# A transformer layer with a routed mixture of experts on one core: the output projection in rounded parts, and the first two experts' preparation in another order

## The chip, the core and the metric

The kernel runs on one core of a Trainium2 chip. The metric is device time in microseconds (us) of one launch. The engines are TensorE (PE, matrix products; its weight loads are PEld), VectorE (DVE), ScalarE (ACT), GpSimd (POOL) and SyncE (SP, which issues most transfers). They run side by side and meet at semaphores; each works off its own instructions in the order in which they are written.

## What is computed

One encoder layer for 512 tokens of 1024 channels, all in float32. Cut to what matters here:

```
h  = rmsnorm(x) * (1 + sc1) + sh1
y  = token_mixer(h)            # attention; ends in (g_a * y_a + g_b * y_b) @ w_o
x2 = x + gt1 * y
h2 = rmsnorm(x2) * (1 + sc2) + sh2
eidx, w = route(h2)            # sigmoid scores, 8 of 64 experts for each token
ffn = swiglu(h2, ws_gate, ws_up, ws_down)                       # shared expert
ffn += sum over chosen experts of w * swiglu(h2, we_gate[e], we_up[e], we_down[e])
out = rmsnorm(x2 + gt2 * ffn)
```

`w_o` is 1024 x 1024. Each expert has two 1024 x 256 matrices (gate, up) and one 256 x 1024 (down).

## The kernel before

**Two ways to multiply.** A float32 product of a 128 x 128 stationary and a 128 x 512 moving tile shows in the trace as two matmul records. Where it pays, the kernel instead splits both operands into a rounded high part (type fp32r, written by a cast on ACT) and the remainder (a subtraction on DVE or POOL, also fp32r), and adds three products: high by high, high by low, low by high. The input projection (line 1695) and the experts' gate and up products (`gate_up`, line 1983) work so; `w_pa`, `w_pb`, `w_o`, the router, the shared expert and the down products are float32.

**Output projection.** PE makes eight column blocks of the two branches' projections (lines 1853 and 1856), and DVE gates and adds each into `merged` (lines 1305 to 1310). PE then waits until all of `merged` is there (`dve_m`) and makes eight units: unit u is token tile n = u // 2, output half i = u % 2, each eight float32 products (line 1890). DVE scales each unit by `gt1`, adds it to `x2` (lines 1330, 1332), and after the second unit of a tile makes the tile's normalised rows `xs` (lines 1334 to 1341; ACT sums the squares, line 812, and takes the root, line 929). `h2_transposes(n)` (line 1871) turns them on PE, `h2_out(n)` copies the two halves out on ACT (line 920) and DVE (line 1317), and `router(n)` (line 1880) makes the scores. After the last tile, ACT takes the exponential of all scores (line 943) and DVE selects experts (lines 1352 to 1407).

**Around it.** SP loads `w_o` (4 MB) and x once more (2 MB into `x2`) as soon as the input projection is done; once `merged` is complete it loads the shared expert's gate and up and those of experts 0 and 1. ACT makes the high parts of experts 0 and 1 (`high_quarter`, line 935, eight casts) right after the last tile's root, ahead of its copy for the last tile's transposes. POOL makes expert 0's four low quarters and one of expert 1; DVE makes expert 1's other three (`low_quarter`, line 1486) just before the expert loop. `slots(e)` (line 1958) finds an expert's tokens, POOL gathers their rows (line 742), `rows(e)` turns them on PE (line 1969), ACT rounds them (line 954), DVE takes the remainders (line 1478).

**Expert loop.** `period(e)` on PE: transposes of expert e-1's activations, `rows(e+2)`, down products of e-1 (line 2003), `slots(e+4)`, `gate_up(e+1)`. Ahead of the loop stand:

```
            rows(0, 0, 16)
            slots(3, 3, 3)
            pe.wait_ge(dve_sh, 2)
            gate_up(0, 0, 0)
            overflow_places()
            rows(1, 1, 16)
            overflow_list()
```

Of the kernel before, what the change touches and what calls it, by code (L numbers as in the profile page):

```python
# [22 lines left out]
P = 128  # L23
D = 1024
# [78 lines left out]
C_OH, C_AT, C_ACT, C_XG, C_HTS = 26624, 27136, 31744, 33344, 37440  # L103
RING = 3
# [17 lines left out]
def build(nc, x, c, w_ada, b_ada, g_mix, w_in, b_gate, rpb, w_pa, w_pb, w_o, g_ffn, w_router, e_bias,  # L122
# [7 lines left out]
    with ExitStack() as ctx:  # L130
# [3 lines left out]
        def sem(name):  # L134
            return ctx.enter_context(nc.semaphore(name))
# [8 lines left out]
        def at(off, n):  # L144
            return arena[:, off:off + n]
# [38 lines left out]
        x2 = at(B_X, 4096).rearrange("p (n d) -> p n d", n=NT)  # L184
# [5 lines left out]
        a2row, sh2row = at(C_YSH, D), at(C_YSH + D, D)  # L190
# [6 lines left out]

        gu_full = [at(C_GU + 4096 * i, 4096) for i in range(RING)]
        gu_lo = [rounded(f"gu_lo_{i}", C_GU + 4096 * i, 4096) for i in range(RING)]
# [15 lines left out]
        pairs = [at(8192 * i, 8192).rearrange("p (q d) -> p q d", q=TOPK) for i in range(PBUF)]  # L215
# [94 lines left out]
        s_wo = sem("s_wo")  # L310
# [60 lines left out]
        dve_m = sem("dve_m")  # L371
        pe_wo = sem("pe_wo")
# [84 lines left out]
        def _(sp):  # L457
# [72 lines left out]
            sp.dma_start(wo, w_o[0].rearrange("(k p) f -> p k f", p=P)).then_inc(s_wo, 16)  # L530
            sp.dma_start(x2, xt).then_inc(s_xr, 16)
# [26 lines left out]
            sp.wait_ge(pe_y, KD)  # L558
            sp.wait_ge(dve_m, 3 * KD)
# [173 lines left out]


# [63 lines left out]
        def _(act):  # L798
# [118 lines left out]

            def h2_out(n):
                act.wait_ge(pe_h2, n + 1)
                act.copy(h2T[:, 0:4, P * n:P * n + P],  # L920
                         bank[0][:, :].rearrange("p (k t) -> p k t", k=4)).then_inc(act_h2, 1)

            for n in range(NT):
                if n:
                    h2_out(n - 1)
                act.wait_ge(dve_u, 4 * n + 4)
# [10 lines left out]
            for n in range(2):  # L937
                for q in range(QUARTERS):
                    high_quarter(n, n, n, q, 1)
# [4 lines left out]
                           scale=-1.0).then_inc(act_rt, 1)  # L944

# [72 lines left out]
        def _(dve):  # L1018
# [281 lines left out]

            for m in range(KD):
# [8 lines left out]
                dve.tensor_tensor(merged[:, m, :], t1, t2, ALU.add).then_inc(dve_m, 1)  # L1310

# [8 lines left out]
            for n in range(NT):  # L1320
                for i in range(2):
                    u = 2 * n + i
                    if n and i:
                        h2_out(n - 1)
                    dve.wait_ge(pe_wo, u + 1)
                    cut = slice(512 * i, 512 * i + 512)
                    ut = wo_tmp[:, cut]
                    if u >= 2:
                        dve.wait_ge(dve_u, 2 * u - 2)
                    dve.tensor_tensor(ut, bank[4 + u % 4][:, :], gt1[:, cut], ALU.mult).then_inc(dve_u, 1)  # L1330
                    dve.wait_ge(dve_u, 2 * u + 1)
                    dve.tensor_tensor(x2[:, n, cut], x2[:, n, cut], ut, ALU.add).then_inc(dve_u, 1)
# [8 lines left out]
                dve.tensor_tensor(xs[:, n, :], xs[:, n, :], sh2row, ALU.add).then_inc(dve_h2r, 1)  # L1341
            h2_out(NT - 1)
# [284 lines left out]
        def _(pe):  # L1627
# [232 lines left out]
            pe.wait_ge(dve_m, 3 * KD)  # L1860
            pe.wait_ge(s_wo, 16)
# [23 lines left out]
            for u in range(2 * NT):  # L1885
                n, i = u // 2, u % 2
                if u >= 4:
                    pe.wait_ge(dve_u, 2 * (u - 4) + 1)
                for k in range(KD):
                    mm = pe.matmul(bank[4 + u % 4][:, :], merged[:, k, P * n:P * n + P],  # L1890
                                   wo[:, k, 512 * i:512 * i + 512], start=(k == 0), stop=(k == KD - 1))
                mm.then_inc(pe_wo, 1)
                if n and i == 0:
                    h2_transposes(n - 1)
                if n and i == 1:
                    router(n - 1)
# [75 lines left out]
            def gate_up(n, s, b):  # L1972
# [8 lines left out]
                for j in range(KD):  # L1981
# [3 lines left out]
                mm.then_inc(pe_gu, 1)  # L1985
# [21 lines left out]
            def period(i, k):  # L2007
# [12 lines left out]
                gate_up(e + 1, (k + 1) % RING, (k + 1) % 2)  # L2020
# [91 lines left out]
```

## Time and profile before

| | us |
|---|---|
| median of 3 runs (lowest, highest) | 1326.81 (1325.97, 1329.70) |
| the profiled execution, its own time | 1327.71 |
| its span, first to last instruction | 1326.0 |
| PE busy in the span | 1246.4 |
| DVE, ACT, POOL busy | 787.0, 548.7, 481.9 |

The profiled execution lies 0.90 us above the median, and 1.7 us of it lie outside the span. The mean granted clock of TensorE is 0.975 of full speed. "Busy" counts overlapping records, so a busy PE is not PE at its peak; the chain of waits, followed back from the last instruction, says which work set the end.

### The profile page before, as it was taken

To read this page: it belongs to the slowest core of one execution; us is meant where nothing else is said; L and a number is where in the kernel's file an instruction comes from. 1 tells how busy PE (TensorE), PEld (TensorE's weight loads), DVE (VectorE), ACT (ScalarE), POOL (GpSimd) and SP (SyncE) were. 2 spreads that over 40 slices of the span, in tenths; PEclk is the share of its full clock that TensorE was granted. 3 is DMA by queue.
4 is the path that set the end of the run, shared out by engine and by line. 5 is a ranking of instruction groups with operands and counts; after the bars stand their busy time and mean duration, and the time that the engine had idled before them with its cause. 6 is when DMAs were issued, how large, how long until landed. Compare 5 with 4: busy or idle time off the path is not lost.

```text
span 1326.0 us, 16697 instructions
## 1 busy us (share of the span) xinstructions
PE 1246.4 (94%) x5462; PEld 876.8 (66%) x5463; DVE 787.0 (59%) x1497; ACT 548.7 (41%) x852; POOL 481.9 (36%) x326
## 2 busy tenths in 40 slices
PE   1899999999998999879999999999999999999995
PEld 1777788777776445557667776777677767776642
DVE  8536511433353424766777777777777777777437
ACT  3332222433332011225555555655655565555311
POOL 1233634224453000324444544454444544454200
PEclk9799999899999999879999999999999999999998
DMA  9766633113215250258999989998999999999478
GB/s 359 223 230 212 206 95 96 33 49 113 63 34 201 93 238 32 96 192 317 350 372 342 362 340 342 345 354 330 360 361 346 382 364 382 366 374 355 182 271 303
DMA packets 118096, 333.72 MB, mean 252 GB/s; under 512 B 18691, under 2 KB 67362, under 8 KB 89250
## 3 DMA queue, kind: packets, MB, share of 16 engines
q1 hardware_dynamic: 97936, 299.48, 61.4%
q0 software_dynamic: 19008, 33.60, 6.8%
q8 instruction: 27, 0.44, 0.1%
q10 hardware_dynamic: 1106, 0.05, 0.1%
q14 instruction: 19, 0.16, 0.0%
HBM read 328.82 MB, written 39.90 MB: 278 GB/s over the span
## 4 chain that ended last, share of the span: by engine, by line
PE 66%; DVE 5%; ACT 2%; POOL 1%; issue 1%; DMA 0%; DVEq 0%; ACTq 0%
PE bank L1983 28%; PE bank L2003 17%; PE bank L1969 4%; PE bank L1890 4%; PE bank L1695 2%; PE bank L1853 2%; PE bank L1901 1%; PE bank L1991 1%; PE bank L2080 1%; PE bank L1807 1%; PE bank L1856 1%; POOL w_lo L679 1%; ACT gu_hi L935 1%; PE bank L1880 1%; DVE arena L1607 1%
## 5 line engine op out<-in xcount | busy, mean ns | idle before, releaser
L935 ACT CAST gu_hi<-arena 128x1024 fp32r<-128x1024 f32 x264 | 263.0, 1050 | 0.0
L2003 PE MATMUL bank<-arena 128*128 128x512 f32 x528 | 238.5, 594 | 2.0 <-DVE arena L1498 2.0
L1486 DVE TENSOR_TENSOR gu_lo<-arena,gu_hi 128x1024 fp32r<-128x1024 f32 x195 | 232.9, 1223 | 0.4
L679 POOL TENSOR_TENSOR gu_lo<-arena,gu_hi 128x1024 fp32r<-128x1024 f32 x69 | 170.0, 2468 | 135.6 <-DVE arena L1341 122.4
L742 POOL DMA_INDIRECT arena<-xn_dram,idx_t x66 | 82.6, 1251 | 371.1 <-DVE idx_t L1473 336.1
L1983 PE MATMUL bank<-gu_hi,rows_h 128*128 128x512 f32 x528 | 214.1, 405 | 3.0 <-issue 3.0
L1983 PE MATMUL bank<-gu_hi,rows_l 128*128 128x512 f32 x528 | 207.9, 394 | 0.0
L1983 PE MATMUL bank<-gu_lo,rows_h 128*128 128x512 f32 x528 | 207.3, 393 | 0.0
L679 POOL TENSOR_TENSOR w_lo<-arena,w_hi 128x1024 fp32r<-128x1024 f32 x46 | 118.8, 2583 | 227.8 <-ACT w_hi L826 227.8
L2003 PEld LDWEIGHTS bank<-arena 128*128 128x128 f32 x528 | 95.3, 190 | 97.9 <-issue 94.7
L1695 PE MATMUL bank<-h_hi,w_hi 128*128 128x512 f32 x368 | 149.3, 406 | 2.9 <-POOL w_lo L679 2.7
L1695 PE MATMUL bank<-h_hi,w_lo 128*128 128x512 f32 x368 | 146.4, 398 | 0.0
L1695 PE MATMUL bank<-h_lo,w_hi 128*128 128x512 f32 x368 | 146.1, 397 | 0.0
L1498 DVE COPY arena<-bank 128x256 f32<-128x256 f32 x66 | 28.0, 424 | 147.8 <-PE bank L1991 147.8
L1983 PEld LDWEIGHTS bank<-gu_hi,rows_h 128*128 128x128 f32 x528 | 100.0, 189 | 22.5 <-issue 3.8
L1983 PEld LDWEIGHTS bank<-gu_hi,rows_l 128*128 128x128 f32 x528 | 100.0, 189 | 21.6
L1983 PEld LDWEIGHTS bank<-gu_lo,rows_h 128*128 128x128 f32 x528 | 100.2, 190 | 19.5 <-issue 0.7
L959 ACT ACTIVATE arena<-bank 128x256 f32<-128x256 f32 x66 | 25.3, 383 | 196.6 <-PE bank L1983 196.6
L826 ACT CAST w_hi<-arena 128x1024 fp32r<-128x1024 f32 x46 | 48.0, 1044 | 135.8 <-DMA arena<-in_w_in 135.8
L954 ACT CAST rows_h<-bank 128x512 fp32r<-128x512 f32 x132 | 70.9, 589 | 68.1 <-PE bank L1969 67.3
L1478 DVE TENSOR_TENSOR rows_l<-bank,rows_h 128x512 fp32r<-128x512 f32 x132 | 84.6, 682 | 1.4 <-ACT rows_h L954 1.4
L1695 PEld LDWEIGHTS bank<-h_hi,w_hi 128*128 128x128 f32 x368 | 69.8, 190 | 22.5 <-POOL w_lo L679 5.2
(276 smaller groups left out, 1651.2 us busy)
## 6 DMA issues: line engine op xcount, KB each, us to landing
arena<-in_we_gate SPq DMA_DIRECT2D x66, 1024.0 KB, 7.2
arena<-in_we_up SPq DMA_DIRECT2D x66, 1024.0 KB, 10.6
arena<-in_we_down SPq DMA_DIRECT2D x66, 1024.0 KB, 9.6
arena<-in_w_ada SPq DMA_DIRECT2D x24, 1024.0 KB, 6.9
arena<-in_w_in SPq DMA_DIRECT2D x46, 512.0 KB, 4.1
arena<-pair_dram SPq DMA_DIRECT2D x4, 2048.0 KB, 17.1
arena<-pair_dram SPq DMA_DIRECT2D x8, 1024.0 KB, 15.4
arena<-in_w_o SPq DMA_DIRECT2D x1, 4096.0 KB, 16.0
```

The source lines that it names most:

```text
L679: pool.tensor_tensor(lo, full, hi.bitcast(F32), ALU.subtract).then_inc(done, 1)
L742: pool.indirect_dma_start(xg[k], None, xn_dram, bass.IndirectOffsetOnAxis(ap=idx_t[:, k, :], axis=0), bounds_check=last_token, oob_is_err= ...
L826: act.copy(w_hi[u % WSLOTS], w_full[u % WSLOTS]).then_inc(act_whi, 1)
L935: act.copy(quarters(gu_hi[b])[:, :, q], quarters(gu_full[s])[:, :, q]).then_inc(act_ehi, 1)
L954: act.copy(rows_h[b][:, 4 * h:4 * h + 4, :], bank[h][:, :].rearrange("p (k s) -> p k s", k=4)).then_inc(act_ht, 1)
L1478: ins = dve.tensor_tensor(rows_l[b][:, 4 * h:4 * h + 4, :], bank[h][:, :].rearrange("p (k s) -> p k s", k=4), rows_h[b][:, 4 * h:4 * h + 4 ...
L1486: return dve.tensor_tensor(quarters(gu_lo[s])[:, :, q], quarters(gu_full[s])[:, :, q], quarters(gu_hi[b])[:, :, q].bitcast(F32), ALU.subtract)
L1695: mm = pe.matmul(ps_proj[u % 2][:, :], w[u % WSLOTS][:, P * k:P * k + P], h[:, k, :], start=(i == 0), stop=(i == 3 * KD - 1))
L1890: mm = pe.matmul(bank[4 + u % 4][:, :], merged[:, k, P * n:P * n + P], wo[:, k, 512 * i:512 * i + 512], start=(k == 0), stop=(k == KD - 1))
L1969: mm = pe.transpose(bank[k // 4][:, P * (k % 4):P * (k % 4) + P], src, ident[:])
L1983: mm = pe.matmul(bank[2 + b][:, :], h[b][:, j, :], w[:, :, j, :], start=(j == 0 and i == 0), stop=(j == KD - 1 and i == 2))
L2003: mm = pe.matmul(bank[4 + i][:, :], aT[b][:, j, :], wd[s][:, j, 512 * i:512 * i + 512], start=(j == 0), stop=(j == 1))
```

## The change

`w_o` and `merged` are split into rounded and low parts, and each product of the output projection becomes three (high by high, high by low, low by high). ACT makes the high parts: eight casts of `w_o`'s first half, then one of each `merged` block, then eight of `w_o`'s second half. POOL makes the sixteen low parts of `w_o`, DVE the eight of `merged`, each behind the next block's merging. The first unit's products wait block by block instead of for the whole.

`w_o` is loaded in two halves. `x2` moves to another place in SBUF, and its load is issued after the branch products. The ring of gate and up weights moves, so the loads of experts 0 and 1 wait for all eight units (`pe_wo`), ahead of the last tile's rows.

The units go in the order `WO_UNITS`, so tiles 0 and 1 are complete after units 2 and 3. The transposes and router products stand behind units 4 to 7. On ACT the high parts of experts 0 and 1 come after the exponential of the scores.

DVE makes expert 1's three low quarters between the one-hot tables of the first slots. On PE `gate_up(0)` is cut into two halves, with `overflow_places` and `rows(1)` between them, and `gate_up(1)` follows `overflow_list` instead of standing at the end of period 0. The shared down products stand at the end in both listings; these lines are not touched.

```diff
+GU_AT = [27648, 4096, 8192]
+X2_AT = 0
+H2_BEHIND = [5, 6, 7]
+WO_UNITS = [(0, 0), (1, 0), (0, 1), (1, 1), (2, 0), (2, 1), (3, 0), (3, 1)]
...
# SP
-            sp.dma_start(wo, w_o[0].rearrange("(k p) f -> p k f", p=P)).then_inc(s_wo, 16)
-            sp.dma_start(x2, xt).then_inc(s_xr, 16)
+            for i in range(2):
+                sp.dma_start(wo[:, :, 512 * i:512 * i + 512],
+                             w_o[0].rearrange("(k p) f -> p k f", p=P)[:, :, 512 * i:512 * i + 512]).then_inc(s_wo[i], 16)
...
             sp.wait_ge(pe_y, KD)
+            sp.dma_start(x2, xt).then_inc(s_xr, 16)
             sp.wait_ge(dve_m, 3 * KD)
...
-            w_gate_up(0, 0)
-            w_gate_up(1, 1)
             for n in range(NT):
+                if n == NT - 1:
+                    sp.wait_ge(pe_wo, 2 * NT)
+                    w_gate_up(0, 0)
+                    w_gate_up(1, 1)
                 sp.wait_ge(dve_h2r, n + 1)
...
# POOL
+            for i in range(2):
+                for k in range(KD):
+                    lo_part(wo_lo[:, k, 512 * i:512 * i + 512], wo[:, k, 512 * i:512 * i + 512], wo_hi[i][k],
+                            act_whi, UNITS + GATE_UNITS + KD * i + k + 1, pool_wlo)
...
# ACT
+            def wo_high(i):
+                act.wait_ge(s_wo[i], 16)
+                for k in range(KD):
+                    act.copy(wo_hi[i][k], wo[:, k, 512 * i:512 * i + 512]).then_inc(act_whi, 1)
+            wo_high(0)
+            for m in range(KD):
+                act.wait_ge(dve_m, 3 * m + 3)
+                act.copy(merged_hi[:, m, :], merged[:, m, :]).then_inc(act_mh, 1)
+            act.wait_ge(pe_y, KD)
+            wo_high(1)
...
-            for n in range(2):
-                for q in range(QUARTERS):
-                    high_quarter(n, n, n, q, 1)
             h2_out(NT - 1)
             act.wait_ge(pe_rt, 1)
             act.activation(score.rearrange("p n e -> p (n e)"), bank[2][:, 0:NT * NE], ACT.Exp,
                            scale=-1.0).then_inc(act_rt, 1)
+            act.wait_ge(dve_h2r, NT)
+            for n in range(2):
+                for q in range(QUARTERS):
+                    high_quarter(n, n, n, q, 1)
...
# DVE
+            def merged_low(m):
+                dve.wait_ge(act_mh, m + 1)
+                dve.tensor_tensor(merged_lo[:, m, :], merged[:, m, :], merged_hi[:, m, :].bitcast(F32),
+                                  ALU.subtract).then_inc(dve_ml, 1)
...
                 dve.tensor_tensor(merged[:, m, :], t1, t2, ALU.add).then_inc(dve_m, 1)
+                if m:
+                    merged_low(m - 1)
+            merged_low(KD - 1)
...
+            for u, (n, i) in enumerate(WO_UNITS):
+                if u in H2_BEHIND:
+                    h2_out(H2_BEHIND.index(u))
+                dve.wait_ge(pe_wo, u + 1)
...
+                if i:
+                    modulated(n)
...
             for e in range(2, AHEAD):
+                low_quarter(1, 1, 1, e - 2)
                 one_hot(e, e, e, None)
                 indices(e - 1, e - 1, (e - 1) % 2, e - 1, None)
+            low_quarter(1, 1, 1, 2).then_inc(dve_elo, 1)
             shared_activations(1)
...
-            for q in range(QUARTERS - 1):
-                ins = low_quarter(1, 1, 1, q)
-            ins.then_inc(dve_elo, 1)
...
# PE
-            pe.wait_ge(dve_m, 3 * KD)
-            pe.wait_ge(s_wo, 16)
...
+            for u, (n, i) in enumerate(WO_UNITS):
                 if u >= 4:
                     pe.wait_ge(dve_u, 2 * (u - 4) + 1)
                 for k in range(KD):
+                    if u == 0:
+                        pe.wait_ge(dve_ml, k + 1)
+                    if n == 0:
+                        pe.wait_ge(pool_wlo, UNITS + GATE_UNITS + KD * i + k + 1)
+                    token, cut = slice(P * n, P * n + P), slice(512 * i, 512 * i + 512)
+                    for part, (a, w) in enumerate(((merged_hi, wo_hi[i][k]), (merged_hi, wo_lo[:, k, cut]),
+                                                   (merged_lo, wo_hi[i][k]))):
+                        mm = pe.matmul(bank[4 + u % 4][:, :], a[:, k, token], w, start=(k == 0 and part == 0),
+                                       stop=(k == KD - 1 and part == 2))
                 mm.then_inc(pe_wo, 1)
+                if u == 5:
+                    router(0)
+                elif u == 6:
+                    router(1)
+                if u in (4, 5, 6):
+                    h2_transposes(u - 4)
+                if u == 7:
+                    router(2)
...
-                gate_up(e + 1, (k + 1) % RING, (k + 1) % 2)
+                if not first:
+                    gate_up(e + 1, (k + 1) % RING, (k + 1) % 2)
...
-            gate_up(0, 0, 0)
+            gate_up(0, 0, 0, 0, KD // 2)
             overflow_places()
             rows(1, 1, 16)
+            gate_up(0, 0, 0, KD // 2, KD)
             overflow_list()
+            gate_up(1, 1, 1)
```

## Rows read from the trace of the kernel before

**Rows 1.** Busy time and instructions by engine, TensorE clock, DMA share, GB/s, three stretches.

```profile
464.00:530.00 66.00, 65.04 (x206) 33.41 (x207) 23.49 (x45) 8.73 (x17) 0.00 (x0) 1.00 0.34 135
...
560.00:603.00 43.00, 35.17 (x159) 23.38 (x157) 27.14 (x60) 11.23 (x17) 7.94 (x6) 0.84 0.50 182
...
700.00:1200.00 500.00, 500.00 (x2247) 354.50 (x2247) 370.81 (x637) 290.20 (x392) 230.84 (x147) 1.00 0.94 357
```

**Rows 2.** Chain of waits that ended last, in order of time: start us, us, what.

```profile
495.58 6.92 PE bank L1890 x16
...
529.72 7.56 ACT gu_hi L935 x8
...
574.57 7.31 PE bank L1983 x24
585.60 3.50 DVE gu_lo L1486 x3
590.81 7.71 PE bank L1983 x24
599.65 3.44 PE bank L2003 x8
603.16 5.57 PE bank L1983 x24
```

**Rows 3.** Timeline of PE, 460 to 541 us: start, us, instruction, idle before it.

```profile
460.01 1.88 PE L1856 MATMUL bank<-arena 128*128 128x512 f32 x4
464.00 20.87 PE L1890 MATMUL bank<-arena 128*128 128x512 f32 x48 [2.11 <-DVE arena L1310]
485.82 1.16 PE L1871 MATMUL bank<-ident,arena 128*128 128x128 f32 x8 [0.96 <-DVE arena L1341]
...
510.09 1.89 PE L1880 MATMUL bank<-arena 128*128 128x64 f32 x16
...
528.23 5.38 PE L1901 MATMUL bank<-arena 128*128 128x384 f32 x16
533.44 1.10 PE L1871 MATMUL bank<-ident,arena 128*128 128x128 f32 x8
537.82 3.67 PE L1880 MATMUL bank<-arena 128*128 128x64 f32 x16 [3.27 <-ACT arena L920]
```

**Rows 4.** Timeline of DVE, 461 to 602 us.

```profile
461.93 0.69 DVE L1305 SCALAR_TENSOR_TENSOR arena<-arena,bank 128x512 f32<-128x512 f32 x1 [3.14 <-PE bank L1856]
...
526.70 0.69 DVE L1330 TENSOR_TENSOR arena<-bank,gt 128x512 f32<-128x512 f32 x1 [5.73 <-PE bank L1890]
...
532.11 1.22 DVE L1341 TENSOR_TENSOR arena<-arena 128x1024 f32<-128x1024 f32 x1
534.59 0.69 DVE L1317 COPY arena<-bank 128x512 f32<-128x512 f32 x1 [1.25 <-PE bank L1871]
...
600.52 1.28 DVE L1478 TENSOR_TENSOR rows_l<-bank,rows_h 128x512 fp32r<-128x512 f32 x2
```

**Rows 5.** Timeline of ACT, 541 to 601 us.

```profile
541.53 0.38 ACT L943 ACTIVATE arena<-bank 128x256 f32<-128x256 f32 x1 [2.46 <-PE bank L1880]
...
599.68 1.07 ACT L954 CAST rows_h<-bank 128x512 fp32r<-128x512 f32 x2 [0.74 <-PE bank L1969]
```

**Rows 6.** Timeline of POOL, 533 to 546 us.

```profile
533.42 11.67 POOL L679 TENSOR_TENSOR gu_lo<-arena,gu_hi 128x1024 fp32r<-128x1024 f32 x5 [122.41 <-DVE arena L1341]
```

**Rows 7.** Costliest groups: line, engine, operation, tiles, count, busy, mean ns, idle before.

```profile
L1983 PE MATMUL bank<-gu_hi,rows_l 128*128 128x512 f32 x528 | 207.9, 394 | 0.0
...
L679 POOL TENSOR_TENSOR w_lo<-arena,w_hi 128x1024 fp32r<-128x1024 f32 x46 | 118.8, 2583 | 227.8 <-ACT w_hi L826 227.8
```

**Rows 8.** DMA issues, 400 to 640 us: count, KB each, median us to landing.

```profile
arena<-in_we_up SPq DMA_DIRECT2D x8, 1024.0 KB, 10.8
...
arena<-in_w_o SPq DMA_DIRECT2D x1, 4096.0 KB, 16.0
```

**Rows 9.** Busy PE, its granted clock, DMA share and GB/s, one stretch.

```profile
590.50:595.00 4.50, 4.45 (x14) 0.50 0.00 2
```

More of the change, by code:

```diff
@@ L103 @@
 C_OH, C_AT, C_ACT, C_XG, C_HTS = 26624, 27136, 31744, 33344, 37440
+GU_AT = [27648, 4096, 8192]
+X2_AT = 0
+MERGED_HI = 27648
+WO_HI = [[31744, 32256, 32768, 14336, 14848, 42560, 43072, 44640], [4096 + 512 * k for k in range(8)]]
+H2_BEHIND = [5, 6, 7]
+WO_UNITS = [(0, 0), (1, 0), (0, 1), (1, 1), (2, 0), (2, 1), (3, 0), (3, 1)]
 RING = 3
@@ L183, in build @@
         wo = at(B_WO, 8192).rearrange("p (k f) -> p k f", k=KD)
-        x2 = at(B_X, 4096).rearrange("p (n d) -> p n d", n=NT)
+        x2 = at(X2_AT, 4096).rearrange("p (n d) -> p n d", n=NT)
+        merged_hi = rounded("merged_hi", MERGED_HI, 4096).rearrange("p (k t) -> p k t", k=KD)
+        merged_lo = rounded("merged_lo", A_HT, 4096).rearrange("p (k t) -> p k t", k=KD)
+        wo_lo = rounded("wo_lo", B_WO, 8192).rearrange("p (k f) -> p k f", k=KD)
+        wo_hi = [[rounded(f"wo_hi_{i}_{k}", WO_HI[i][k], 512) for k in range(KD)] for i in range(2)]
         xs = at(C_XS, 4096).rearrange("p (n d) -> p n d", n=NT)
@@ L196, in by_row @@
             return v.rearrange("p (a k f) -> p a k f", a=2, k=KD)
-        gu_full = [at(C_GU + 4096 * i, 4096) for i in range(RING)]
-        gu_lo = [rounded(f"gu_lo_{i}", C_GU + 4096 * i, 4096) for i in range(RING)]
+        gu_full = [at(GU_AT[i], 4096) for i in range(RING)]
+        gu_lo = [rounded(f"gu_lo_{i}", GU_AT[i], 4096) for i in range(RING)]
         gu_hi = [rounded(f"gu_hi_{i}", C_HI + 4096 * i, 4096) for i in range(2)]
@@ L214, in build @@
                   for i in range(2)]
-        pairs = [at(8192 * i, 8192).rearrange("p (q d) -> p q d", q=TOPK) for i in range(PBUF)]
+        pairs = [at(4096 + 8192 * i, 8192).rearrange("p (q d) -> p q d", q=TOPK) for i in range(PBUF)]
         fin = at(C_XG, 4096).rearrange("p (n d) -> p n d", n=NT)
@@ L309, in build @@
         s_wpb = sem("s_wpb")
-        s_wo = sem("s_wo")
+        s_wo = [sem(f"s_wo_{i}") for i in range(2)]
         s_xr = sem("s_xr")
@@ L923, in _ @@
             for n in range(NT):
-                if n:
-                    h2_out(n - 1)
-                act.wait_ge(dve_u, 4 * n + 4)
+                if n == 2:
+                    h2_out(0)
+                elif n == 3:
+                    h2_out(1)
+                    h2_out(2)
+                act.wait_ge(dve_u, 2 * WO_UNITS.index((n, 1)) + 2)
                 sum_squares(x2[:, n, :], xs[:, n, :], n, act_ss)
@@ L1318, in h2_out, with modulated @@
                                 bank[1][:, :].rearrange("p (k t) -> p k t", k=4)).then_inc(dve_h2, 1)
[L1320 to L1332, printed above, removed]
+            def modulated(n):
                 dve.wait_ge(act_ss, NT + n + 1)
@@ L1341, in _ @@
                 dve.tensor_tensor(xs[:, n, :], xs[:, n, :], sh2row, ALU.add).then_inc(dve_h2r, 1)
+            for u, (n, i) in enumerate(WO_UNITS):
+                if u in H2_BEHIND:
+                    h2_out(H2_BEHIND.index(u))
+                dve.wait_ge(pe_wo, u + 1)
+                cut = slice(512 * i, 512 * i + 512)
+                ut = wo_tmp[:, 512 * (u % 2):512 * (u % 2) + 512]
+                if u >= 2:
+                    dve.wait_ge(dve_u, 2 * u - 2)
+                dve.tensor_tensor(ut, bank[4 + u % 4][:, :], gt1[:, cut], ALU.mult).then_inc(dve_u, 1)
+                dve.wait_ge(dve_u, 2 * u + 1)
+                dve.tensor_tensor(x2[:, n, cut], x2[:, n, cut], ut, ALU.add).then_inc(dve_u, 1)
+                if i:
+                    modulated(n)
             h2_out(NT - 1)
@@ L1970, in rows, with gate_up @@
                 mm.then_inc(pe_ht, 1)
-            def gate_up(n, s, b):
+            def gate_up(n, s, b, j0=0, j1=KD):
                 pe.wait_ge(dve_ht, n + 1)
@@ L1980, in gate_up @@
                 hi, lo = by_row(gu_hi[b]), by_row(gu_lo[s])
-                for j in range(KD):
+                for j in range(j0, j1):
                     for i, (h, w) in enumerate(((rows_h, hi), (rows_h, lo), (rows_l, hi))):
```

15 lines of the change are left out of this document (5 added, 10 removed).

## The prediction, made before the changed kernel was run

> **What bounds the kernel now.** I read the busy time by stretches first. From 700 to 1200 us PE is busy in all 500 us at the full granted clock, while DVE, ACT and POOL have room: the expert loop is bound by its products, and the diff leaves its instructions as they are. From 464 to 530 us (output projection) PE is busy in 65 of 66 us at full clock, and POOL does nothing at all. From 560 to 603 us (the way into the loop) PE is busy in 35 of 43 us, and its clock averages 0.84 [rows 1]. So the change can move the end by what it takes out of 460 to 605 us and no more; what is gained there passes undiminished through a loop that waits for PE alone.
>
> Next the chain of waits, to see what sets the end in that stretch. It runs through the float32 products of the output projection, 6.92 us a unit; then through ACT's eight casts for experts 0 and 1, which have nothing to do with the scores and yet stand on the way to them; then the first experts' products, the second of them behind DVE's three low quarters; then the loop's pair of 3.44 us down products and 5.57 us gate and up products [rows 2].
>
> Last the timelines of each engine, from which the sum is made.
>
> **Step 1, an earlier start.** The last branch product ends at 460.01 + 1.88 = 461.9 us; the first unit waits until 464.00 for DVE's last sum [rows 3]. In the new order it waits block by block. One block costs DVE three operations, from 461.93 to 463.9 for the last, and had 3.14 us of idle time before it [rows 4]; a fourth operation of 0.69 fits there. The low part of block 5 is made behind block 6, near 459, so PE starts at 461.9. Blocks 6 and 7 are needed at 466.1 and 466.8; their low parts are done near 464.6 and 465.4 (ACT's cast of the last block in between, about 0.55). Gain 2.1.
>
> **Step 2, units in rounded parts.** The trace of before has no rounded product of these tiles. The nearest row is the loop's: 24 products of the same size, three for each of eight blocks, in 5.57 us [rows 2]. From 464.00 to the last transposes at 533.44 lie 69.44 us: three transposes (0.9 each), three routers (1.73), the shared products of three tiles (5.2), 0.96 idle, and eight units, which leaves 6.92 for one, as the chain has it [rows 2, 3]. Eight units gain 8 x (6.92 - 5.57) = 10.8. From below: each record of such a product is 394 ns long on average, while 24 of them take 5.57 us from start to start, so 232 ns is what counts [rows 7]; the other end of this is a rival.
>
> **Step 3, no idle at the first transposes.** PE idled 0.96 us for DVE at 485 [rows 3]. The new order completes tile 0 after unit 2, at 461.9 + 3 x 5.57 = 478.6; from the end of a unit to its rows DVE and ACT take 526.5 to 533.3, 6.8 us [rows 4], so they are there at 486, and PE comes for them at 489.8. Units 4 to 7 wait only for DVE's first operation on units 0 to 3. Gain 0.96. Tile 3's rows are ready 6.8 us after unit 7, where PE has 1.7 + 5.2 us of router and shared products: just covered, as before. Sum so far: the last transposes start at 461.9 + 8 x 5.57 + 2.7 + 5.2 + 5.2 = 519.6, 13.9 earlier.
>
> **Step 4, the scores no longer wait for the casts.** Before, from the last transposes at 533.44 to the last router at 537.82 are 4.38 us, because ACT's half of the copy stood behind its casts, and after 3.27 us of idle the router takes 3.67 in place of 1.89 us [rows 2, 3]. After: 1.15 to the copy and 0.69 for it (DVE's, at 534.59; ACT now as early) and 0.1, so 1.94, and the router at full clock. Gain 2.44 + 1.78 = 4.2. The exponential, at 541.53 [rows 5], moves 18.1 us forward, and the selection on DVE and the slots with it.
>
> **What the moved work costs.** ACT's casts of `w_o`'s first half follow its last copies for the attention, with nothing else to do until the residual; behind them wait the casts of `merged`, and behind those DVE, which may be late by several microseconds before PE lacks a bank. If `w_o` came whole only after 16 us [rows 8], near 434, the casts (at most 0.95 each, the price of one twice as wide [rows 2]) would end by 442, and DVE has 3 us of slack in each later block. The x load, now at 462, is half of `w_o`'s size, so at most 16 us: the first residual sum may wait, but PE needs only DVE's first operation of unit 0, at 484.
>
> POOL makes the second half's low parts from 465.1 on. Sixteen low parts are new, none of this width was timed; a part twice as wide takes 11.67 / 5 = 2.33 alone and 2.58 beside the attention [rows 6, 7]. Half of that is 1.17 to 1.29, so the eighth is ready at 474.5 to 475.4; PE needs it at 477.9, for the last block of unit 2. I take 1.29, nothing lost. The other bound, 2.58 however narrow, is a rival.
>
> The 2.58 against 2.33 has a reading of its own. The Trainium skill, page "SBUF — State Buffer", section "Who interferes with whom", says that a DVE instruction with two SBUF inputs and a GpSimd instruction that reads SBUF hold one shared port in turn, each for its whole length. Here that would put the four DVE subtractions and sums of 465 to 475 us (0.69 each) into POOL's row: 475.4 + 2.8 = 478.2, which makes the sum 0.3 us worse. By the rows alone nothing is lost.
>
> SP now issues the weights of experts 0 and 1 at 512.7 in place of 465.8, and behind them the last tile's rows, the first down weights and the rest of its queue. A load takes 10.8 us at the median with another ahead of it [rows 8]; four should be there by 526, ACT's casts end at 532 and POOL's five quarters (11.67) at 537. The first gate and up products come at 557.6. The cover is 20 us; without it each microsecond of delay costs one.
>
> **Step 5, into the loop.** I give times on the old clock (18.1 later than the new one). Two of DVE's low quarters (3.50 / 3 = 1.17) fall into its waits for slots; the third pushes expert 0's remainders, and `gate_up(0)` starts at 574.57 + 1.17 = 575.7. Then 7.31 for it (its start at low clock), 1.0 for `rows(1)`, 0.9 for the overflow products and 5.57 for `gate_up(1)` with no wait before it: 590.5, where before it ended at 590.81 + 7.71 = 598.5. Those 8 us are not kept. `rows(2)` now starts at 590.5; ACT rounds 1.1 later, DVE's remainders end 2.1 after that (599.68 to 601.80 in the loop [rows 4, 5]), at 593.7; then DVE makes the three low quarters of expert 2 and an index, 3.7 us, before it copies the activations for the first down products. Down 0 starts at 597.9 instead of 599.65. What is late next is thus DVE. PE idles about 5 us around `rows(3)`, and the trace shows what follows such a gap: a granted clock of 0.50, 1.2 GHz, in 590.5 to 595, behind the wait for DVE's low quarters [rows 2, 9], 7.31 to 7.71 in place of 5.57, so 1.74 to 2.14 lost [rows 2]. Then 597.9 + 3.44 + 0.1 + 5.57 + 1.74 to 2.14 = 608.7 to 609.1 for the end of `gate_up(2)`, before 603.16 + 5.57 = 608.7. Loss 0 to 0.4; I take 0.3. From here each expert takes the same time as before.
>
> **Sum.** 2.1 + 10.8 + 0.96 + 4.2 - 0.3 = 17.8. The profiled execution took 1327.71, so 1309.9; it lies 0.90 above the median of 1326.81, so 1309.0 for the median. Bounds: if the clock holds at full after the gap, step 5 gains 1.7, 1307.0. If the second half of `gate_up(0)` and `gate_up(1)` run at low clock too, 2 x 2.1 more is lost, 1313.2.
>
> **Rivals.** (a) *The clock holds* through the way into the loop, since the low quarters no longer stand between the first two experts: 1307.0. For it, no gap lies before `gate_up(1)`; against it, the gap around `rows(3)` is longer than those that cost the clock before. 0.12.
>
> (b) *POOL is late* for unit 2, by width-independent parts or by waiting for DVE: at 2.58 each the eighth ends at 465.1 + 20.6 = 485.7, 7.8 late, with the clock's 2 up to 9.8: 1317 to 1319; at 0.3 to 3 late, 1309.3 to 1312. Against it, DVE and ACT casts of half the width cost about half. 0.10.
>
> (c) *The other side: rounded products cost what their records say.* Were 394 ns [rows 7] the true step, a unit would take 24 x 0.394 = 9.5 us, 2.5 more than float32; 8 x (9.5 - 5.57) = 31 worse than forecast, 1340. It decides from 0.325 us a product on (17.8 / 192 + 0.232). Against it stands the chain's 5.57 for 24 [rows 2]. 0.03.
>
> (d) *The gain is given back*, because the late weights of experts 0 and 1 reach POOL after 546 (old clock 564): with 18 us of lateness 1327, no change. Against it, 10.8 and 16.0 us are the landings seen [rows 8]. 0.03.
>
> **How the numbers follow.** Forecast 0.72, with 1307.5 to 1311.5 as its own range; a to d as given. The range for 8 in 10 takes in a, the low-clock bound and the mild part of b: 1305.5 to 1314.5. A measurement of this kernel tells 0.3% (4 us) from no change; faster by more holds the forecast, a and b, 0.94; within 0.3% d, 0.03; slower c, 0.03.
>
> **What would show it.** A first unit at 462 with no idle before or between the units; 5.6 us a unit; the exponential at 523.4; `gate_up(1)` ending near 572.4 and then PE idle around `rows(3)`, waiting for DVE; `gate_up(2)` ending near 591; the loop's 3.44 and 5.57 us as before. Wrong: idle in unit 2 behind POOL, a clock below 1.00 between 462 and 520, or PE waiting for the casts or low parts of expert 0.

## The result, and the profile after

The changed kernel took 1318.5 us (median of 9 runs, 1316.1 to 1322.28), the kernel before 1326.71 us beside it (9 runs, 1325.0 to 1330.92): a ratio of 0.993, 95% interval 0.9913 to 0.9947. It is faster, by 8.2 us. The forecast was 17.8, and 1318.5 lies 4 us above the upper end of the range. The profiled execution took 1319.27 us with a span of 1317.5, 8.5 under the span of before.

Three views of the profile after show where the other half went. First the busy time by stretches (columns as in [rows 1]): the units, the selection of experts, the way to the first expert.

```profile
462.30:522.00 59.70, 58.82 (x298) 48.75 (x297) 33.06 (x58) 14.96 (x27) 10.95 (x8) 1.00 0.44 172
523.00:542.00 19.00, 8.99 (x38) 4.82 (x38) 17.96 (x61) 8.43 (x10) 11.96 (x5) 0.79 0.48 191
542.00:565.00 23.00, 18.91 (x69) 9.26 (x67) 18.73 (x40) 1.67 (x3) 3.15 (x3) 0.87 0.25 70
```

In the units PE is busy for 58.82 of 59.70 us, at full clock (1.00), as forecast. In the second stretch it is DVE that is busy (17.96 of 19 us), PE only 8.99, and POOL works for 11.96 us at its five low quarters. Next the chain of waits (start us, us, what).

```profile
462.31 27.26 PE bank L1941 x120
...
523.01 0.39 ACT arena L977
...
529.46 2.29 DVE grp L1408
531.77 2.48 DVE arena L1412
534.27 2.46 DVE arena L1413
...
541.70 0.72 PE bank L1975 x10
...
542.72 9.54 PE bank L1956 x16
...
564.74 4.55 PE bank L2038 x12
...
573.89 5.70 PE bank L2038 x24
...
586.70 6.33 PE bank L2059 x8
593.12 5.56 PE bank L2038 x24
```

Five units run in 27.26 us with no gap, 5.45 each, where one took 6.92 [rows 2]. The exponential comes at 523.01, against 541.53 [rows 5]: 18.5 earlier, and the forecast's 523.4. But behind it three DVE operations of some 2.4 us each stand on the chain, and the first gate and up products start only 9.8 us earlier (564.74 for 574.57). The timeline of DVE in the selection shows them with their shapes.

```profile
525.54 1.57 DVE L1402 TENSOR_TENSOR arena<-arena,ebias 128x256 f32<-128x256 f32 x1
527.15 2.27 DVE L1406 MAX8 arena<-arena 128x8 f32<-128x8 f32 x32
529.46 2.27 DVE L1408 TENSOR_TENSOR grp<-arena 128x32 f32<-128x32 f32 x1
531.77 2.47 DVE L1412 TENSOR_TENSOR arena<-grp 128x256 f32<-128x256 f32 x1
534.27 2.44 DVE L1413 TENSOR_TENSOR arena<-grp 128x256 f32<-128x256 f32 x1
536.75 0.42 DVE L1414 TENSOR_TENSOR arena<-arena,before 128x256 f32<-128x256 f32 x1
```

In the profile before, the lines that answer to L1408 and L1412, and on its chain the first two of PE's products behind the selection:

```profile
547.72 0.22 DVE L1360 TENSOR_TENSOR grp<-arena 128x32 f32<-128x32 f32 x1
547.97 0.43 DVE L1364 TENSOR_TENSOR arena<-grp 128x256 f32<-128x256 f32 x1
...
553.83 0.47 PE bank L1920 x10
...
554.60 8.60 PE bank L1901 x16
```

And the timeline of POOL after the change, its only arithmetic between 460 and 545 us.

```profile
465.61 10.95 POOL L696 TENSOR_TENSOR wo_lo<-arena,wo_hi 128x512 fp32r<-128x512 f32 x8 [24.01 <-ACT wo_hi L943]
...
524.47 11.96 POOL L696 TENSOR_TENSOR gu_lo<-arena,gu_hi 128x1024 fp32r<-128x1024 f32 x5 [47.91 <-ACT gu_hi L972]
```

From 524.47 to 536.43 POOL subtracts. The DVE operations with two inputs that are issued in that time take 1.57, 2.27, 2.47 and 2.44 us; the same addition, L1414, takes 0.42 as soon as POOL is done. The 32 MAX8 between them, with one input, take the 2.27 us that they take elsewhere. In the profile before, the same five quarters ran from 533.42 to 545.09 [rows 6] and reached only 3.6 us into the selection, which began at 541.53: the casts that held up the scores also held the scores behind most of POOL's work.

The chain of each kernel, cut at the end of the branch products and at the start of the exponential, of `gate_up(0)` and of `gate_up(2)`, gives the loss by stage. The branch products end at 458.1 to 462.7 us in the executions of the changed kernel and of those made from it, with nothing changed ahead of them, so I compare the lengths of stages. The first column runs from the end of the branch products to the exponential.

| kernel | to exponential | to `gate_up(0)` | to `gate_up(2)` | to the end |
|---|---|---|---|---|
| before | 79.6 | 33.0 | 28.6 | 722.8 |
| changed | 60.7 | 41.7 | 28.4 | 724.4 |
| forecast | 61.5 | 34.2 | 27.7 | 722.8 |

(The forecast's row: 79.6 less the 18.1 of steps 1 to 4; 33.0 and the 1.17 of step 5; step 5's net loss of 0.3 leaves a gain of 0.9 for the third.) The 8.7 us lost in the second stage are 6.4 in the selection (from the exponential to PE's first product behind it, 12.3 before and 18.7 after), 1.2 behind it (most of it in the sixteen shared products on the chain, 9.54 us for 8.60: PE had idled 10 us, and its granted clock in them is 0.74, before it was 0.82) and 1.1 from the third low quarter, the one part that was forecast (1.17).

### The profile page after: what moved, and what is told of

The parts are those of the page before. It is cut to its first block, busy times and chain, and to the rows that moved or that the text cites. A ratio compares the mean times of both kernels' runs of the same rounds, so it can differ in the third digit from the quotient of the medians.

```text
span 1317.5 us, 16884 instructions
## 1 busy us (share of the span) xinstructions
PE 1234.0 (94%) x5526; PEld 886.1 (67%) x5527; DVE 804.2 (61%) x1505; ACT 561.9 (43%) x876; POOL 507.5 (39%) x342
## 4 chain that ended last, share of the span: by engine, by line
PE 67%; DVE 3%; POOL 1%; DMA 1%; ACT 1%; issue 1%; SPq 0%; DVEq 0%; ACTq 0%
PE bank L2038 28%; PE bank L2059 18%; PE bank L2024 4%; PE bank L1941 3%; PE bank L1742 2%; PE bank L1900 2%; PE bank L1956 2%; PE bank L2047 1%; DMA arena<-pair_dram 1%; PE bank L2139 1%; PE bank L1854 1%; PE bank L1903 1%; POOL w_lo L696 1%; PE bank L1925 1%; PE bank L2146 1%
## 5 line engine op out<-in xcount | busy, mean ns | idle before, releaser
L2059 PE MATMUL bank<-arena 128*128 128x512 f32 x528 | 241.2, 600 | 5.1 <-DVE arena L1546 5.1
L2038 PEld LDWEIGHTS bank<-gu_hi,rows_l 128*128 128x128 f32 x528 | 99.6, 189 | 21.6
```

Source lines behind the costliest of these rows:

```text
L2038: mm = pe.matmul(bank[2 + b][:, :], h[b][:, j, :], w[:, :, j, :], start=(j == 0 and i == 0), stop=(j == KD - 1 and i == 2))
L2059: mm = pe.matmul(bank[4 + i][:, :], aT[b][:, j, :], wd[s][:, j, 512 * i:512 * i + 512], start=(j == 0), stop=(j == 1))
```

## The experiments

Theory A: POOL's reading of SBUF, now beside the selection, lengthens DVE's operations with two inputs. Theory B: it is the transfers of the weights of experts 0 and 1, which now land at that time. Theory C: the loss is PE's, its clock and the gaps in the first period. Ratios are to runs of the kernel before on the same chip.

### POOL silent

The changed kernel without POOL's five low quarters; ACT writes zeros in their place. So this kernel leaves out the low parts of expert 0 and of a quarter of expert 1.

```diff
-            for q in range(QUARTERS):
-                low_quarter(0, 0, 0, q)
-            low_quarter(1, 1, 1, QUARTERS - 1)
```

> The changed kernel, but POOL's five low quarters ahead of the gathers are left out; ACT writes zeros in their place (five copies behind its eight casts), so the low parts of expert 0 and a quarter of expert 1's are left out. Weights, their transfers and ACT's casts stay. Theory A (DVE's selection waits for POOL's subtractions): from the exponential to the last cast of the selection 11 to 12 us in place of 18.6, the two short sums of group scores back at 0.2 and 0.43 us; 1310 to 1312 us. Theory B (the late weights landing in SBUF, or ACT's casts, slow DVE): both are still there, 18.6 us stays, 1318 us. Theory C (the loss lies in the order of the first experts): 1318 us.

Measured: 1308.54 us (4 runs, 1306.61 to 1310.09), ratio 0.9841 (0.9817 to 0.9864). The second stage is 34.7 us long instead of 41.7, all others as in the changed kernel (60.7, 28.5, 723.8). DVE's timeline, the lines that answer to L1408 and L1412:

```profile
526.59 0.22 DVE L1409 TENSOR_TENSOR grp<-arena 128x32 f32<-128x32 f32 x1
526.84 0.42 DVE L1413 TENSOR_TENSOR arena<-grp 128x256 f32<-128x256 f32 x1
```

0.22 for 2.27 and 0.42 for 2.47. The transfers were not touched, so B falls. With POOL silent the four stages add up to 847.7 us, where the forecast has 846.2 and the changed kernel 855.2. (The kernel before took 1329.04 us beside these runs, so the ratio and the stages say more here than the distance to 1318.5.)

### POOL busy, but writing

The same kernel, and POOL fills a scratch tile 25 times at the same moment. The same parts are left out.

> As pool_silent, but POOL fills a small scratch tile 25 times in that stretch (writes only, reads nothing). If what DVE waits for is POOL's reading, the selection takes 11 to 12 us as in pool_silent. If any work of POOL holds DVE up, its short operations with two inputs lengthen to about the length of one fill.

Measured: 1309.04 us (one run). Stages 60.7, 33.9, 28.3, 723.8. Timelines of POOL and DVE:

```profile
522.75 11.88 POOL L793 MEMSET dist<- 128x384 f32 x25 [47.87 <-ACT gu_hi L976]
...
526.61 0.22 DVE L1416 TENSOR_TENSOR grp<-arena 128x32 f32<-128x32 f32 x1
526.87 0.42 DVE L1420 TENSOR_TENSOR arena<-grp 128x256 f32<-128x256 f32 x1
...
532.86 0.47 DVE L1440 CAST arena<-arena 128x256 bf16<-128x256 f32 x1
```

POOL is as busy as with the quarters (11.88 us), and the operations with two inputs are untouched. Some operations with one input get a little longer (the cast 0.47, without POOL 0.29). It is POOL's reading that costs, not its being busy.

### The quarters behind the selection's first half

```diff
-            pool.wait_ge(dve_h2r, NT)
+            pool.wait_ge(dve_sel, 1)
```

> The changed kernel, but POOL starts its five low quarters only when the selection is done. Theory A: the selection takes 11 to 12 us, so ends 6 to 7 us earlier; the quarters then meet the tables behind it, where four or five sums and products with two inputs in SBUF wait up to 2 us each, so the tables end at most 2 us earlier than in the changed kernel and the time is 1315 to 1319 us: the loss moves, it does not go. Theory B: the selection still takes 18 us, since weights and casts stay, and the quarters come 17 us later: slower, 1320 to 1325 us.

Measured: 1320.78 us (4 runs, 1319.41 to 1322.14), ratio 0.9934 (0.9912 to 0.9957): no better than the changed kernel (0.993). The time is above the expected 1315 to 1319, but the kernel before took 1329.04 us beside these runs, 2.3 more than beside the changed kernel. POOL, and DVE before and after POOL's start:

```profile
534.80 12.59 POOL L696 TENSOR_TENSOR gu_lo<-arena,gu_hi 128x1024 fp32r<-128x1024 f32 x5 [57.88 <-DVE arena L1432]
...
528.65 0.22 DVE L1408 TENSOR_TENSOR grp<-arena 128x32 f32<-128x32 f32 x1
...
537.32 2.52 DVE L1438 TENSOR_TENSOR arena<-arena,wsum 128x256 f32<-128x256 f32 x1
539.88 2.76 DVE L1440 CAST shared<-arena 128x256 bf16<-128x256 f32 x1
```

The selection is clean, and the tables behind it are now hit: 2.52 for L1438, and 2.76 for a cast that takes 0.73 undisturbed. The loss went along with the quarters (second stage 44.6). That DVE's table work stands on the same path was known; that casts would be hit as hard was not.

### The kernel before, with the casts late

The kernel before with one edit of the change: ACT's eight casts of experts 0 and 1 behind the exponential. Their weights have long landed there, and no product is rounded.

```diff
-            for n in range(2):
-                for q in range(QUARTERS):
-                    high_quarter(n, n, n, q, 1)
             h2_out(NT - 1)
             act.wait_ge(pe_rt, 1)
             act.activation(score..., scale=-1.0).then_inc(act_rt, 1)
+            for n in range(2):
+                for q in range(QUARTERS):
+                    high_quarter(n, n, n, q, 1)
```

> The kernel before with one edit: ACT's eight casts for experts 0 and 1 stand behind the exponential, as in the changed kernel. Weights are long there. By step 4 of the prediction alone 4.2 us are gained, 1322.5. Theory A: POOL's quarters move from ahead of the selection into it, 5 to 6 us lost against 4.2 gained: 1326 to 1329, not faster. Theory B with the weights' transfers as the cause: nothing lands there, 1322.5.

Measured: 1330.08 us (10 runs), ratio 1.0011 (0.9995 to 1.0028): no gain. The stages are 75.5, 40.2, 28.8 and 723.0. The exponential is 4.1 us earlier in its stage (step 4 of the forecast had 4.2), and the next stage is 7.2 longer. POOL and DVE:

```profile
538.60 11.96 POOL L679 TENSOR_TENSOR gu_lo<-arena,gu_hi 128x1024 fp32r<-128x1024 f32 x5 [128.00 <-ACT gu_hi L935]
...
543.59 2.28 DVE L1360 TENSOR_TENSOR grp<-arena 128x32 f32<-128x32 f32 x1
545.90 2.47 DVE L1364 TENSOR_TENSOR arena<-grp 128x256 f32<-128x256 f32 x1
```

The same lengths with no weight in flight for these experts: B falls a second time, and step 4 alone is worth nothing.

### The changed kernel with float32 units

```diff
-                    for part, (a, w) in enumerate(((merged_hi, wo_hi[i][k]), (merged_hi, wo_lo[:, k, cut]),
-                                                   (merged_lo, wo_hi[i][k]))):
-                        mm = pe.matmul(bank[4 + u % 4][:, :], a[:, k, token], w, ...)
+                    mm = pe.matmul(bank[4 + u % 4][:, :], merged[:, k, token], wo[:, k, cut], ...)
```

> The changed kernel with the products of w_o in float32 again, and without the roundings and low parts that only these products need (ScalarE's casts of w_o and of the merged rows, VectorE's low parts of the merged rows, GpSimd's low parts of w_o). The order of the units, the loads by halves and everything behind them stay as changed. The prediction puts the rounding at 10.8 us (8 units of 6.92 against 5.57 us); the changed kernel's 5.45 a unit would make it 11.8. If the units set the end, as they did before: 1329 to 1331 us. The rival: the block-wise waits were what started TensorE early, and without VectorE's low parts and GpSimd's subtractions in 465 to 475 us VectorE's merge ends sooner: 1326 to 1328. If the rounding were not on the path at all, 1318 to 1320.

Measured: 1327.31 us (12 runs, 1325.5 to 1329.02), ratio 0.9992 (0.9981 to 1.0003): against 0.993 for the changed kernel, so the rounding is worth 0.6%, some 8 to 9 us (9.6 by the stages of the two profiled executions); the expected 1329 to 1331 were a little too high, and 1326 to 1328, the rival's, holds the value. Stages 71.9, 41.4, 28.1, 723.3. Chain of waits:

```profile
461.23 34.34 PE bank L1926 x80
...
541.91 2.48 DVE arena L1399
```

6.87 a unit (34.34 for five), and the first stage 11.2 us longer than with rounded parts (forecast 10.8). With all else of the change in place the stage is 7.7 us shorter than before (71.9 for 79.6), and the next is 8.4 longer (41.4 for 33.0), with the line that answers to L1412 on the chain again: everything but the rounding cancels out.

### The low quarters of experts 0 and 1 off the selection

POOL makes two of the eight quarters, behind the second gather; DVE makes three of expert 0 between the slots and three of expert 1 behind the overflow work. Nothing is left out.

```diff
# POOL
-            for q in range(QUARTERS):
-                low_quarter(0, 0, 0, q)
-            low_quarter(1, 1, 1, QUARTERS - 1)
...
                 gather(e, e % RING)
+                if e == 1:
+                    low_quarter(0, 0, 0, QUARTERS - 1)
+                    low_quarter(1, 1, 1, QUARTERS - 1)
# DVE
             for e in range(2, AHEAD):
-                low_quarter(1, 1, 1, e - 2)
+                low_quarter(0, 0, 0, e - 2)
...
             overflow()
+            for q in range(QUARTERS - 1):
+                ins = low_quarter(1, 1, 1, q)
```

> The changed kernel with all low quarters of experts 0 and 1 behind the selection: DVE makes three of expert 0 where the change put expert 1's, three of expert 1 behind the overflow flags; POOL makes one of each behind its second gather. Nothing is left out. Theory A (POOL's subtractions in the selection are the loss): selection 11 to 12 us, 1309 to 1312 us, as with the quarters left out (1308.5), plus what the moved quarters cost, at most 2 us. If the quarters simply have to be paid for somewhere, as when POOL made them behind the selection (1320.8): 1316 us or more.

Measured: 1309.51 us (4 runs, 1309.06 to 1311.53), ratio 0.9852 (0.9822 to 0.9881). Stages 60.7, 36.5, 28.6, 723.9: 5.2 of the 8.7 us are back, and this profiled execution began its units 4.2 us earlier than that of the changed kernel, so the stages are the better measure. What is still lost shows in the timelines of DVE and POOL:

```profile
547.29 4.23 DVE L1534 TENSOR_TENSOR gu_lo<-arena,gu_hi 128x1024 fp32r<-128x1024 f32 x1
...
545.78 4.65 POOL L696 TENSOR_TENSOR gu_lo<-arena,gu_hi 128x1024 fp32r<-128x1024 f32 x2
```

The third quarter, 1.22 us elsewhere, waits for both of POOL's.

### The second rows ahead of `gate_up(1)`

For theory C, on PE alone: `rows(2)` goes ahead of `gate_up(1)`, `slots(4)` into its middle.

```diff
             overflow_list()
-            gate_up(1, 1, 1)
+            rows(2, 2, 16)
+            gate_up(1, 1, 1, 0, KD // 2)
             pe.wait_ge(dve_list, 1)
-            for k in range(TURN):
+            slots(AHEAD, 0, AHEAD)
+            gate_up(1, 1, 1, KD // 2, KD)
+            for k in range(1, TURN):
```

> The changed kernel with one edit on PE: the transposes of expert 2's rows stand before expert 1's gate and up products again, and expert 4's slots in the middle of them. POOL's quarters stay in the selection. Step 5 of the prediction says that DVE's and ACT's work for expert 2 starts with those transposes and PE then idles for it: with them 6 us earlier, both gaps of PE around expert 3's rows close and the first down products run at full clock, 3.5 us in place of 6.3; 6 to 8 us less, 1310.5 to 1312.5. Rival: something else holds PE there (weights of expert 3, its gather), then under 2 us less.

Measured: 1309.88 us (4 runs, 1309.05 to 1312.65), ratio 0.9857 (0.9826 to 0.9888). The third stage is 21.6 us, 6.8 shorter; the second stays long (40.5). In the changed kernel PE's timeline has the two gaps that the forecast named:

```profile
582.56 1.13 PE L2024 MATMUL bank<-ident,arena 128*128 128x128 f32 x8 [1.67 <-DVE rows_l L1526]
586.70 6.33 PE L2059 MATMUL bank<-arena 128*128 128x512 f32 x8 [3.01 <-DVE arena L1546]
```

The products behind them take 6.33 us where the loop's take 3.44. With the rows first there is no gap; the same line of the timeline:

```profile
580.24 3.60 PE L2059 MATMUL bank<-arena 128*128 128x512 f32 x8
```

So C describes a real loss, but one that the kernel before had too (28.6 us), and not where the forecast failed.

### Shared products into PE's waits

The kernel with the low quarters off the selection, and the second pair of shared products before the selection's and the tables' ends, so that PE would not idle.

```diff
+            pe.wait_ge(act_rt, 1)
+            shared_products(1, 0, 0, KD)
             pe.wait_ge(dve_sel, 1)
...
+            shared_products(1, 1, 0, KD)
             pe.wait_ge(dve_tabs, 1)
             slots(0, 0, 0)
-            shared_products(1, 1, 0, KD // 2)
             slots(1, 1, 1)
-            shared_products(1, 1, KD // 2, KD)
             slots(2, 2, 2)
```

> lows_moved, and the shared expert's second half of gate and up products in PE's waits for the selection and its tables, not behind them. If from the selection on PE's 14 us of shared products set the time of the first rows: 3 to 7 us less than lows_moved, 1303 to 1308. If DVE's tables and the first gather do: within 1 us of lows_moved.

Measured: 1314.34 us (4 runs, 1312.3 to 1316.71), ratio 0.989 (0.986 to 0.9921): a miss, nearly 5 us slower than without the edit. The stretches on either side of the first slots:

```profile
519.00:542.00 23.00, 23.00 (x82) 11.27 (x81) 18.94 (x78) 8.99 (x11) 0.00 (x0) 1.00 0.40 159
542.00:560.00 18.00, 5.23 (x31) 4.41 (x30) 17.09 (x31) 1.07 (x2) 9.11 (x6) 0.58 0.56 212
```

PE is busy without a break, so the first slots wait for it (541.91 for 539.49), and then it has little left to do while the gather is under way: 5.23 of 18 us, at 0.58 of the clock. The second stage is 38.5 us, 2.0 longer than without the edit. The later slots are only 0.4 of that; 1.6 are the third low quarter, which takes 5.84 us for 4.23 beside POOL's two:

```profile
547.84 5.84 DVE L1534 TENSOR_TENSOR gu_lo<-arena,gu_hi 128x1024 fp32r<-128x1024 f32 x1
...
547.95 4.64 POOL L696 TENSOR_TENSOR gu_lo<-arena,gu_hi 128x1024 fp32r<-128x1024 f32 x2
```

Moving the shared products gained nothing: on the chain DVE's tables and quarters now fill the stretch in which the shared products stood (542.5 to 547.8 us), and the third quarter meets POOL's two. The profiled execution, the fastest of the four, is 2.7 us longer than that of the kernel without the edit; where the rest of the 5 us lies, no trace shows.

Together with the rows first, the sum of the three edits:

> The three edits together: lows_moved, shared products early, rows of expert 2 first. If they attack separate waits, their gains add: 1318.5 - 8 - 4 - 7 = 1299, between 1295 and 1304. If they share a wait (PE's clock after one gap, DVE's time before expert 2): 1303 to 1308.

Measured: 1306.45 us (4 runs, 1305.28 to 1308.23), ratio 0.9828 (0.9798 to 0.9858). Stages 60.7, 38.5, 20.9 and 723.4: the third edit still costs its 2 us in the second stage, the rows first give all of theirs. Of the two expectations, 1299 and 1303 to 1308, the second holds.

### The two edits that paid, together

> The changed kernel with two edits together, each of which was measured alone: no low quarter of experts 0 and 1 beside the selection (1309.5 us alone, 9.0 less than the changed kernel) and the second row transposes ahead of gate_up(1) on TensorE, slots(4) in its middle (1309.9 us alone, 8.6 less). If the loss in the selection and the gap in the first period are two places on one path, the two gains add: 1301 us, range 1299 to 1303. The rival is that the low quarters which moved into the stretch before gate_up(1) reach the second edit's new order late (the three DVE quarters of expert 1 stand behind the overflow work, and gate_up(1) is now wanted at nearly the same time): then part of one gain is given back, 1304 to 1307.

Measured: 1304.84 us (5 runs, 1302.4 to 1305.5), ratio 0.9818 (0.9798 to 0.9838). The gains did not quite add: 1301 was expected, and the rival's 1304 to 1307 holds the value. The stages are 60.7, 37.9, 20.8 and 723.6. The rows do in the third what they did alone; the second is 1.4 longer than with the quarters alone, 1.0 of it in the shared products, 9.80 us for 8.76, at a granted clock of 0.72 for 0.80. The rival's place, `gate_up(1)` waiting for its low parts, was not it: its two halves follow on the rows with no wait.

In the last kernel POOL's second quarter goes behind the fourth gather.

```diff
                 if e == 1:
                     low_quarter(0, 0, 0, QUARTERS - 1)
-                    low_quarter(1, 1, 1, QUARTERS - 1)
+            low_quarter(1, 1, 1, QUARTERS - 1)
```

> As the kernel before it, with GpSimd's low quarter of expert 1 behind the fourth gather instead of the second. With low quarters moved alone, VectorE's third low quarter of expert 0 took 4.23 us, against 2.7 undisturbed, while GpSimd's two quarters ran from 545.8 to 550.4. If GpSimd's second quarter is what holds it, the third quarter gets up to 2 us shorter and gate_up(0) that much earlier: 0.5 to 2 us under the kernel before it. The rival is that TensorE waits for the first gather there in any case: no difference, within 0.5 us.

Measured: 1302.15 us (5 runs, 1299.97 to 1304.99), ratio 0.9809 (0.9788 to 0.983), the lowest median of all; its interval and that of the kernel above overlap, so the gain of this edit is read from the trace. Timelines of DVE and POOL:

```profile
547.79 1.94 DVE L1534 TENSOR_TENSOR gu_lo<-arena,gu_hi 128x1024 fp32r<-128x1024 f32 x1
...
546.27 2.36 POOL L696 TENSOR_TENSOR gu_lo<-arena,gu_hi 128x1024 fp32r<-128x1024 f32 x1
...
554.68 3.06 DVE L1465 CAST ovfb<-ovf 64x3 bf16<-64x3 f32 x1
```

And the start of `gate_up(2)` on its chain of waits:

```profile
574.78 5.57 PE bank L2041 x24
```

The third quarter takes 1.94 for 4.23, 2.3 us less (undisturbed it is 1.22; the 2.7 of the expectation is in no trace), and the second stage is 33.5, near the 33.0 before the change. (Of its 4.4 us against the kernel above some 2 are the shared products, at full clock in this execution.) POOL's moved quarter, from 555.33 to 557.71, now holds a cast of 64x3 elements for 3.06 us.

## Why the prediction missed, step by step

Predicted 17.8, found 8.5 in the spans. By stages: +0.8 up to the exponential, -7.5 from there to `gate_up(0)`, -0.7 to `gate_up(2)`, -1.5 behind it, and -0.4 because this execution reached the units later; together -9.3.

**Steps 1 to 3 were right.** The units start at the end of the branch products, run without a gap, and take 5.45 us against 5.57; the float32 run puts the rounding at 11.2 against 10.8. The first stage is 18.9 us shorter, forecast 18.1.

**Step 4 was right in its own numbers and failed in its last clause**, "and the selection on DVE and the slots with it". The exponential did move 18.1 us and more, and the kernel before with the casts late, where it alone moves, shows 4.1 of the 4.2. But the selection did not come along in its old length. The step took the selection as a block of DVE work with a start, and didn't ask what runs on the other engines at its new place. POOL's quarters were counted only by when they must be ready ("the cover is 20 us"); they were in time, and the cost was what they did to DVE meanwhile: 18.7 us of selection for 12.3. The numbers were at hand: quarters from 533.42 to 545.09 [rows 6], an exponential at 541.53 [rows 5]. Moving the exponential by 18 and the quarters by 9 us puts 12 us of POOL's reading onto a chain of short operations with two inputs; the forecast's own times, the exponential at 523.4 and the quarters done at 537, stand side by side. The quarters follow ACT's casts, and the change put the casts right behind the exponential. The 1.2 us of PE's low clock behind the longer selection are a second term that the forecast did not have.

The rule for it was even weighed: the Trainium skill, page "SBUF — State Buffer", section "Who interferes with whom", has a DVE instruction with two SBUF inputs contend with a GpSimd instruction that reads SBUF, and not with one that only writes it. The runs agree on both halves (2.27 us beside reading quarters, 0.22 beside fills). The forecast applied it to `w_o`'s low parts, with 0.3 us, and not to the five quarters that it had moved itself. Beside `w_o`'s low parts DVE's operations do get longer, and it costs nothing, because PE needs DVE's result later; DVE's residual sum beside POOL and after it:

```profile
470.91 1.55 DVE L1387 TENSOR_TENSOR arena<-arena 128x512 f32<-128x512 f32 x1
...
479.45 0.69 DVE L1387 TENSOR_TENSOR arena<-arena 128x512 f32<-128x512 f32 x1
```

**Step 5 was right in its mechanism.** The third low quarter cost 1.1 (1.17). `gate_up(1)` follows without a wait, the time that this gains is not kept, and DVE is late next: gaps of 1.67 and 3.01 us at the places named. The clock after them cost 6.33 - 3.44 = 2.9 us on the down products instead of 1.74 to 2.14, the 0.7 of the third stage.

**The rivals.** (a) did not happen: the clock fell. (b), POOL late for unit 2, did not: eight parts in 10.95 us, 1.37 each where 1.29 was taken, done at 476.6, and PE without a gap. That its 1317 to 1319 holds the measured time is chance. Its mechanism, POOL and DVE in each other's way, was the one that decided, at another place and with DVE as the one that waits. (c) fell with 5.45 us a unit. (d) did not: the gain was given back in part, but by no late weight.

The 1.5 us behind `gate_up(2)` are explained in part. The other kernels made from the changed one need 723.3 to 723.9 us there, before 722.8. From `gate_up(2)` to the last gate and up products both kernels take nearly the same (644.9 and 644.6 us); 1.25 us lie behind those. There a read of the pair rows, the experts' results, stands on the chain of after:

```profile
1292.18 14.21 DMA arena<-pair_dram
```

DVE waits 0.65 and 0.30 us for such reads, at 1295 and 1306 us; in the profile before it never waits for one there. Why these reads hold DVE up after the change is not shown; such reads stand on the chains of all the experiments as well.

## What to carry to other kernels

When a chain of short VectorE operations is moved, lay GpSimd's timeline beside its new place, and look for operations that read SBUF: a cover is not only a question of when the covered work is ready, but of what it does to the engine it shares with. Price each step at the end of its stage, not at its first instruction: the earlier scores, right by themselves, were worth nothing (ratio 1.0011) while what stood behind them was held. And compare executions by the length of stages where the place of the start varies.

## What the runs showed of the hardware that was not expected

The loss does not shrink with the size of an operation: a 64x3 cast took 3.06 us and a 128x32 addition 2.27, beside GpSimd instructions of 2.33 to 2.39 us. Operations with one input are not safe either: a cast took 2.76 for 0.73, while MAX8 in the selection was not lengthened in any profile. The Trainium skill, page "SBUF — State Buffer", section "Who interferes with whom", names copies, casts and scalar operations among those that can take the shared port when their operands meet its conditions; these casts agree. And the wait is not always for one instruction: issued at 547.29 into the first of two GpSimd quarters (545.78 to 550.43), VectorE's quarter took 4.23 us and ended 1.1 us behind the second, so it waited for both; in the kernel with shared products in PE's waits it was issued at 547.84, while GpSimd was issuing a gather, 0.1 us ahead of two quarters, and took 5.84. In the selection, by contrast, one VectorE operation came in between each two of GpSimd's. No run shows what decides between the two.
